# One channel tile of a 31-tap convolution moved from VectorE to GpSimd, and the branches in their natural order

**Profiler page.** The page is one execution under the profiler, slowest core; times in us unless marked ns, Lnnn a source line. Parts: engine busy times, 40 slices in busy tenths (PEclk is TensorE's granted clock), DMA queues, the critical chain, the costliest instruction groups (busy, mean ns, idle before and its releaser), DMA issues. The chain is left out here.

```text
span 2470.2 us, 40060 instructions
## 1 busy us (share of the span) xinstructions
PE 2431.5 (98%) x16270; PEld 2212.7 (90%) x16270; DVE 1537.1 (62%) x2151; ACT 1439.4 (58%) x1891; POOL 286.7 (12%) x336
## 2 busy tenths in 40 slices
PE   7999999999999999999899999999999999999999
PEld 7999999999999999998589999967777788999998
DVE  7656656767565867565567676642676433676664
ACT  7546466554466665567665564754765465654743
POOL 1001010110111010111001110110001111010100
PEclk9999999999999999999999999999999999999999
DMA  7657593684687585698136766974556888576855
GB/s 206 163 154 186 150 224 91 154 214 120 156 204 187 145 219 133 170 221 197 43 69 171 196 161 163 231 180 116 124 111 148 185 187 188 136 184 159 201 155 149
DMA packets 245030, 404.35 MB, mean 164 GB/s; under 512 B 12384, under 2 KB 170720, under 8 KB 244848
## 3 DMA queue, kind: packets, MB, share of 16 engines
q0 software_dynamic: 47808, 174.08, 38.0%
q1 hardware_dynamic: 197040, 227.72, 28.8%
HBM read 225.60 MB, written 2.10 MB: 92 GB/s over the span
## 5 line engine op out<-in xcount | busy, mean ns | idle before, releaser
L765 PE MATMUL ps<-xbH,wH 128*128 128x256 f32 (+1 forms) x2800 | 786.2, 281 | 2.4 <-DVE m L1884 1.2
L765 PE MATMUL ps<-xbL,wH 128*128 128x256 f32 (+1 forms) x2800 | 785.9, 281 | 0.0
L765 PE MATMUL ps<-xbH,wL 128*128 128x256 f32 (+1 forms) x2800 | 785.5, 281 | 0.0
L600 POOL DMA_DIRECT2D wL<-raw x332 | 286.5, 863 | 2156.3 <-ACT wL L1161 2128.0
L765 PEld LDWEIGHTS ps<-xbH,wH 128*128 128x128 f32 x2800 | 526.3, 188 | 4.2 <-issue 3.3
L765 PEld LDWEIGHTS ps<-xbL,wH 128*128 128x128 f32 x2800 | 525.8, 188 | 0.4
L765 PEld LDWEIGHTS ps<-xbH,wL 128*128 128x128 f32 x2800 | 525.9, 188 | 0.0
L1161 ACT ACTIVATE wL<-raw 128x1024 fp32r<-128x1024 f32 x332 | 350.3, 1055 | 226.2 <-PE ps L641 175.8
L1157 ACT ACTIVATE wH<-wS 128x1024 fp32r<-128x1024 f32 x200 | 212.7, 1063 | 423.4 <-DVE wS L1637 407.1
L1162 ACT ACTIVATE wH<-raw 128x1024 fp32r<-128x1024 f32 x375 | 393.1, 1048 | 76.8 <-PE ps L641 64.4
L641 PE MATMUL ps<-aH,wH 128*128 128x264 f32 (+1 forms) x1232 | 350.6, 331 | 7.9 <-issue 7.2
(11 more groups left out here) (290 smaller groups left out, 3177.6 us busy)
## 6 DMA issues: line engine op xcount, KB each, us to landing
wL<-raw POOLq DMA_DIRECT2D x332, 512.0 KB, 5.7
raw<-in_ffn_w_gate SPq DMA_DIRECT2D x88, 512.0 KB, 5.2
raw<-in_ffn_w_up SPq DMA_DIRECT2D x88, 512.0 KB, 5.7
raw<-in_ffn_w_down SPq DMA_DIRECT2D x88, 512.0 KB, 5.6
raw<-in_w_in SPq DMA_DIRECT2D x56, 512.0 KB, 4.2
raw<-in_w_ffn_in SPq DMA_DIRECT2D x44, 512.0 KB, 5.2
raw<-in_w_ffn_out SPq DMA_DIRECT2D x22, 512.0 KB, 5.1
raw<-in_w_o SPq DMA_DIRECT2D x12, 512.0 KB, 5.3
```

Source lines behind the costliest of these rows:

```text
L600: nc.gpsimd.dma_start(wL[:, u % RING, :], raw[:, UNITS[u].raw % RAW, :], accum_op=ALU.add).then_inc(lo_in[u % RING], 16)
L765: ins = nc.tensor.matmul(ps[:, 2 * s + j, 0:TH], lhs, rhs, start=p in (1, 5, 2) and k == q == 0, stop=p in (2, 3, 4) and k == KP - 1 and q ...
```

**Timings so far.**

| | before |
|---|---|
| time, median of three runs | 2475.51 us (2472.3 to 2481.91) |
| the profiled execution: its time, its span | 2472.3 us, 2470.2 us |
| TensorE matmul busy | 2431.5 us (98%) |
| VectorE busy | 1537.1 us (62%) |
| ScalarE busy | 1439.4 us (58%) |
| GpSimd busy | 286.7 us (12%) |
| granted TensorE clock, mean | 0.998 |

**Reference program.**

```python
def causal_depthwise_conv(x, w):      # y[t,c] = sum_k w[k,c] * x[t-(W-1)+k, c]
    ...

def second_block(x, ...):
    u = rms_norm(x, mix_norm_g[l])
    proj = u @ w_in[l]
    q, k, v, cf_val, cf_gate, sc_x, sc_bg, sc_cg, gates = jnp.split(proj, SPLIT_IDX, axis=-1)
    ...
    o = stick_breaking_attention(q, k, v).transpose(0, 2, 1, 3).reshape(b, s, W_ATTN)   # 8 heads
    y_a = o @ w_attn_out[l]

    hb = cf_val * jax.nn.sigmoid(cf_gate)
    hb = causal_depthwise_conv(hb, conf_dw_w[l]) + conf_dw_b[l]      # 31 taps, 512 channels
    hb = jax.nn.silu(layer_norm(hb, conf_ln_g[l], conf_ln_b[l]))
    y_b = hb @ w_conf_out[l]

    hc = sc_bg * causal_depthwise_conv(sc_cg * sc_x, sc_conv_w[l])   # 3 taps
    y_c = hc @ w_sc_out[l]

    g = jax.nn.sigmoid(gates.reshape(b, s, N_BRANCH, D_MODEL) + gate_b[l])
    merged = g[:, :, 0] * y_a + g[:, :, 1] * y_b + g[:, :, 2] * y_c
    x = x + merged @ w_o[l]
    ...                                                              # feed-forward
```

**Patch.** GpSimd computes channel tile 0 of the long convolution, each tap a multiplication and an addition, two taps after each of its weight DMAs from the first unit of `sc` on. VectorE computes tiles 1 to 3, one after another, with none after a head's logits, seven after its sums and ten after its values, instead of 2, 4 and 4. The layer norm moves beside the first branch, and the branches run in the order attention, long convolution, short convolution. The high and low parts of the short convolution are made within the layer norm's last step. Some SBUF areas are placed anew.

```diff
@@ -45,7 +45,7 @@
 CW = 512
 CT = CW // P
 CONV, SCW = 31, 3
-BRANCHES = (0, 2, 1)
+POOL_PACE = 2
 RING = 5
 RAW = 6
 UW = 1024
...
@@ -600,6 +603,29 @@
                     nc.gpsimd.dma_start(wL[:, u % RING, :], raw[:, UNITS[u].raw % RAW, :],
                                         accum_op=ALU.add).then_inc(lo_in[u % RING], 16)
 
+            def taps(a, b):
+
+                for tap in range(a, b):
+                    wt = gcol("conf_dw_w_2", tap * CT)
+                    if tap == 0:
+                        pool.wait_ge(dve_done, at("dve", "hb0"))
+                        nc.gpsimd.tensor_scalar(conv[:, 0, :], hb[:, 0, 0:SEQ], wt, gcol("conf_dw_b_2", 0),
+                                                ALU.mult, ALU.add).then_inc(taps_done, 1)
+                    else:
+                        pool.wait_ge(taps_done, tap_count(tap - 1))
+                        nc.gpsimd.tensor_scalar(tapped, hb[:, 0, tap:tap + SEQ], wt, None,
+                                                ALU.mult).then_inc(taps_done, 1)
+                        pool.wait_ge(taps_done, tap_count(tap) - 1)
+                        nc.gpsimd.tensor_tensor(conv[:, 0, :], tapped, conv[:, 0, :],
+                                                ALU.add).then_inc(taps_done, 1)
+
+            u, n = POOL_FROM, 0
+            lows(u)
+            while n < CONV:
+                u += 1
+                lows(u)
+                taps(n, min(n + POOL_PACE, CONV))
+                n += POOL_PACE
             lows(NUNITS)
 
 
...
@@ -1104,10 +1130,11 @@
                                           (inner[b][0][:, k, :], inner[b][1][:, k, :]),
                                           k == 0, k == CT - 1)
                         done(ins, f"y{b}:{2 * p + e}")
-                    if turn == 1 and p == 0:
+                    if b == 0 and p == 0:
+                        pe.wait_ge(taps_done, tap_count(CONV - 1))
                         stats("st:mean", group("st:mean"), [conv[:, c, :] for c in range(CT)], ones,
                               f"conv{CONV - 1}:{CT - 1}")
-                    if turn == 1 and p == 1:
+                    if b == 0 and p == 1:
                         stats("st:lnv", group("st:lnv"), [ss[:, 0:SEQ]], ones, f"ss:ln:{CT - 1}")
             count[0] = 0
             for p in range(4):
...
@@ -1553,10 +1580,11 @@
                            f"hbn{c}")
                         act.wait_ge(act_done, at("act", f"hbn{c}"))
                         fn(nc.scalar.activation(hbH[:, c, :], hbn[:, c % 2, 0:SEQ], ACT.Copy), f"hbh{c}")
-
-            for turn, b in enumerate(BRANCHES):
+                        fn(nc.scalar.activation(hcH[:, c, :], hcr[:, c, :], ACT.Copy), f"hch{c}")
+
+            for b in range(3):
                 for p in range(4):
-                    j = (turn * 4 + p) * 3
+                    j = (b * 4 + p) * 3
                     after("br", j, f"gate{b}:u{U0['br'] + j}")
                     after("br", j + 1, f"gate{b}:{2 * p + 1}")
                     for e in range(2):
@@ -1565,15 +1593,11 @@
                         fn(nc.scalar.activation(t2[:, e, 0:SEQ], t1[:, e, 0:SEQ], ACT.Sigmoid,
                                                 bias=gcol("gate_b_2", b * KD + d)), f"sig{b}:{d}")
                     after("br", j + 2, f"y{b}:{2 * p + 1}")
-                    if turn == 2:
+                    if b == 2:
                         for d in (2 * p, 2 * p + 1):
                             on_dve(f"mg:{d}")
                             fn(nc.scalar.activation(mgH[:, d, :], merged[:, d, :], ACT.Copy), f"mgh:{d}")
-                    if turn == 0:
-                        on_dve(f"hcr{p}")
-                        on_dve(f"conv{CONV - 1}:0")
-                        fn(nc.scalar.activation(hcH[:, p, :], hcr[:, p, :], ACT.Copy), f"hch{p}")
-                    elif turn == 1:
+                    if b == 0:
                         layer_norm(p + 1)
             for p in range(4):
                 after("wo2", 2 * p, f"wo2:u{U0['wo2'] + 2 * p}")
@@ -2194,7 +2218,7 @@
                 own()
 
 
-            tap_order = [(tap, 2 * half + e) for half in range(CT // 2) for tap in range(CONV) for e in range(2)]
+            tap_order = [(tap, c) for c in range(1, CT) for tap in range(CONV)]
             tap_done, inputs = [0], [0]
 
             def taps(n):
...
@@ -2290,6 +2313,7 @@
                     taps(ahead[since])
                     if e == f == 1:
                         behind = (what, n)
+            taps(CONV * CT)
 
 
             def layer_norm(p):
@@ -2312,18 +2336,18 @@
                                 on_act(f"hbn{c - 2}")
                             do(V.tensor_tensor(lnt[:, c % 2, 0:SEQ], conv[:, c, :], rl[:, 0:SEQ], ALU.mult), f"ln:{c}")
                         if c:
-                            on_act(f"hbh{c - 1}")
+                            on_act(f"hch{c - 1}")
                             do(V.tensor_tensor(hbL[:, c - 1, :], hbn[:, (c - 1) % 2, 0:SEQ], f32(hbH[:, c - 1, :]),
                                                ALU.subtract), f"hbl{c - 1}")
-
-
-            for turn, b in enumerate(BRANCHES):
+                            do(V.tensor_tensor(hcL[:, c - 1, :], hcr[:, c - 1, :], f32(hcH[:, c - 1, :]),
+                                               ALU.subtract), f"hcl{c - 1}")
+
+
+            for b in range(3):
                 for p in range(4):
                     own()
                     for e in range(2):
                         scaled(t1[:, e, 0:SEQ], f"gate{b}:{2 * p + e}", SEQ)
-                    if turn == 0:
-                        taps(6)
                     for e in range(2):
                         d = 2 * p + e
                         name = f"y{b}:{d}"
@@ -2335,16 +2359,12 @@
                             do(V.tensor_tensor(m[:, e, 0:SEQ], slot(name, SEQ), t2[:, e, 0:SEQ], ALU.mult), "rd:" + name)
                             own()
                             do(V.tensor_tensor(merged[:, d, :], merged[:, d, :], m[:, e, 0:SEQ], ALU.add),
-                               *([f"mg:{d}"] if turn == 2 else []))
-                        if turn == 2:
+                               *([f"mg:{d}"] if b == 2 else []))
+                        if b == 2:
                             on_act(f"mgh:{d}")
-                            do(V.tensor_tensor(merged_low(d), merged[:, d, :], f32(mgH[:, d, :]), ALU.subtract),
+                            do(V.tensor_tensor(mgL[:, d, :], merged[:, d, :], f32(mgH[:, d, :]), ALU.subtract),
                                f"mgl{d}")
-                    if turn == 0:
-                        taps(6 if p < 3 else CONV * CT)
-                        on_act(f"hch{p}")
-                        do(V.tensor_tensor(hcL[:, p, :], hcr[:, p, :], f32(hcH[:, p, :]), ALU.subtract), f"hcl{p}")
-                    elif turn == 1:
+                    if b == 0:
                         layer_norm(p + 1)
             for d in range(KD):
                 on_pe(f"wo2:{d}")
```

More of the change, by code:

```diff
@@ L205, with tap_count @@
     SLOT_ADDS.append((SLOT_ADDS[_u - RING] if _u >= RING else 0) + (_unit.raw is not None and _u not in BY_DVE))
+POOL_FROM = U0["sc"]
+def tap_count(tap):
+    return 2 * tap + 1
 def landed(r):
@@ L355, in program @@
         zc = zk + 2 * CT * SEQ * 4
-        hb = place("hb", [P, CT, hbw], F32, za + (2 * CT * SEQ - CT * hbw) * 4)
+        hb = place("hb", [P, CT, hbw], F32, za)
         xc = place("xc", [P, 2, scw], F32, z1 + 6 * T1 * 4)
         tri = [sum(SEQ - i * P for i in range(j)) for j in range(NT + 1)]
-        spls = place("spls", [P, tri[NT]], F32, za)
-        assert CT * hbw + tri[NT] <= 2 * CT * SEQ
-        assert CT * SEQ <= 2 * CT * SEQ - 2 * hbw
+        spls = place("spls", [P, tri[NT]], F32, za + CT * hbw * 4)
+        tapped = place("tapped", [P, SEQ], F32, za + (CT * hbw + tri[NT]) * 4)[:, :]
+        assert CT * hbw + tri[NT] + SEQ <= 2 * CT * SEQ
         v2 = place("v2", [P, NT, CW], F32, zs)
@@ L376, in program @@
         o2H = place("o2H", [P, CT, SEQ], F32R, zk + CT * SEQ * 4)
-        hbH = place("hbH", [P, CT, SEQ], F32R, zk)
-        hbL = place("hbL", [P, CT, SEQ], F32R, zk + CT * SEQ * 4)
-        hcH = place("hcH", [P, CT, SEQ], F32R, za)
+        hbH = place("hbH", [P, CT, SEQ], F32R, za)
+        hbL = place("hbL", [P, CT, SEQ], F32R, za + CT * SEQ * 4)
+        hcH = place("hcH", [P, CT, SEQ], F32R, zc)
         hcL = place("hcL", [P, CT, SEQ], F32R, zc + CT * SEQ * 4)
@@ L385, in program @@
         mgH = place("mgH", [P, KD, SEQ], F32R, za)
[L386 to L390, removed]
+        mgL = place("mgL", [P, KD, SEQ], F32R, zk)
         zt = place("zt", [P, NT + 1, D], F32, zx + 2 * xbytes[T1])
@@ L459, in program @@
         act_done = sem("act_done")
+        taps_done = sem("taps_done")
         s_x = [sem(f"x_in{k}") for k in range(0, KD, 2)]
@@ L572, in _ @@
                     load_pair(SEC[s] + 2 * p * P)
-            for b in BRANCHES:
```

(13 more changed lines are left out.)

**After the run.** The edit cost 0.87% of the run time.

| | before | after |
|---|---|---|
| time, median (lowest to highest) | 2474.36 us (2472.3 to 2481.91) | 2500.39 us (2496.05 to 2502.16) |
| the profiled execution: time, span | 2472.3, 2470.2 us | 2490.05, 2488.1 us |
| VectorE, GpSimd busy | 1537.1, 286.7 us | 1558.2, 383.7 us |

The ratio is 1.0087, with an interval of 1.0069 to 1.0104: slower, by less than one per cent. It rests on more executions than the table has (eighteen of the kernel after), so it is not the quotient of the two medians. VectorE, from which work was taken, is busy longer.

What follows compares the result with a forecast made beforehand. TensorE was taken to bound the stretch where the change acts. 1 to 2 us won and some 3 lost to a VectorE held up by GpSimd turned 2475.5 us into about 1.5 more, 2477 us, range 2470 to 2494.

Steps and rivals of the forecast that it cites:

- what bounds the stretch of the attention heads: Where the change acts, TensorE bounds: idle 0.9 and 0.3 us of 40 from 1800 to 1880 us, then never.
- how little there was to win: In that stretch no matmul is removed; only small TensorE waits can be won, 1 or 2 us.
- late weight DMAs: GpSimd's queue, two taps behind each weight DMA: weights run several units ahead, so a DMA 4 us late is absorbed.
- the moved layer norm: VectorE's remaining 93 taps end before the branches start, so the layer norm can move into the first branch.
- the price of the two engines meeting: VectorE held up by GpSimd while both work: some 3 us lost.
- its strongest rival: Exclusive SBUF lock: 31 taps hold VectorE 38 to 60 us, `spls` 3 us late in six heads; 2494 us; slower 0.27.
- Its test: The lock case set VectorE's hold of 38 to 60 us against some 40 us idle in 150.
- a GpSimd tap of some 2 us: GpSimd behind weight DMAs: a tap estimated from VectorE's 0.54 and 0.68 us nearly doubled, fitting idle gaps of 2.25 to 11.77.
- the room in front of the copy: After a head's sums, seven taps instead of four, 2.2 us more, before a copy where VectorE sat idle 4.15 us.

**Why the prediction was wrong.**

It forecast 2477 us, 2470 to 2494, most likely no change. Measured were 2500.39 us, a ratio of 1.0087 (1.0069 to 1.0104).

**Right: what bounds the stretch of the attention heads, and how little there was to win.** TensorE was idle only 1.2 us in 80 there, and no matmul went away. With GpSimd reduced to one tap, so that VectorE kept its 93 taps and had its relief for nothing, the kernel took the time of the kernel before (ratio 1.0001, 0.9981 to 1.0021); the stretch of six heads shrank by 1.1 us, from 141.98 to 140.85, where 1 to 2 us had been forecast.

**Right: late weight DMAs and the moved layer norm cost nothing.** The prediction held that a weight DMA 4 us late would be absorbed, and that the layer norm would fit beside the first branch. With GpSimd kept as busy by memsets instead of taps (106 us in the stretch against 107), the ratio was 0.9991 (0.9969 to 1.0013). The 42 weight DMAs behind the heads take 235.04 us before and 235.03 after.

**Wrong: the price of the two engines meeting, put at some 3 us without a working.** This is the step that failed, and the main cause of the outcome: GpSimd's multiplications and additions read SBUF, and VectorE's operations with two SBUF inputs are held up by them. VectorE's tap went from 742 to 1039 ns, and its operations with an input in PSUM did not change (682 to 689 ns). Against the run with one GpSimd tap, VectorE was busy 34.1 us more in the stretch (144.54 against 110.42), some 2 us of it two taps that fall into the stretch besides, and more than the 23 us of taps that were taken from it in all. It had no idle time left in front of the first six of the stretch's seven copies of a head's values, where it had 1.1 to 5.4 us before. It handed these copies over late, for which TensorE waited up to 6.5 us. TensorE's waits in the six heads rose from 1.2 to 13.8 us, the granted clock of the stretch fell from 1.00 to 0.98, and the stretch took 158.58 us instead of 141.98. Added to the kernel before, with nothing else changed, the same kinds of GpSimd work gave 158.31 us in the stretch and a ratio of 1.0095 (1.0058 to 1.0131). Memsets, which read nothing, gave none of it.

The prediction named this as its strongest rival, at 2494 us and a chance of 0.27 for slower. The mechanism was right, VectorE held up and TensorE waiting for it. The size of the hold was 34 us, below the 38 to 60 that it gave. Its test, the hold against VectorE's idle time over the whole stretch, is not what decides. In the kernel before with GpSimd's work added, the hold was 30.0 us against 39.9 idle and fitted, and the loss was the same, as idle time in front of one copy does not make up for lateness at the next hand-over. Its time was too low by 6 us: it counted waits of 3 us in each of six heads, 18 us, all for `spls` (the input of a head's sums), and the range's upper end was laid on that time instead of behind it. Measured were 13.8 us of waits, 11.1 of them for the next head's input (`qpad`) and up to 6.5 in one head, and 4.0 us more of TensorE's busy time at a lower clock, which it had at nothing.

The Trainium skill (SBUF — State Buffer, Who interferes with whom) says that VectorE instructions with two SBUF inputs contend with GpSimd instructions that read SBUF and not with those that only write, and that whoever is first blocks the other fully. The trace agrees on which operations meet. On the full block it agrees for GpSimd's additions: a tap of 1.67 us that starts 0.4 us behind one ends 0.54 us after it. It does not for the multiplications: a tap that started 0.49 us behind one took 1.06 us and ended 0.34 us before it.

**Wrong: a GpSimd tap of some 2 us.** The working took VectorE's 0.54 and 0.68 us nearly doubled, which is up to 2.4 rather than 2. A tap took 3.35 us, 1.86 for the multiplication and 1.49 for the addition. Most of this is GpSimd's own time: a multiplication took 1.85 us with VectorE idle beside it, and an addition 1.09 beside VectorE's copy from PSUM and a memset. So the additions are held up by VectorE, and the multiplications, with a median of 1.86 us, hardly are. Two taps still fitted behind most weight DMAs, so this did no harm through GpSimd's queue, but it lengthened the time in which VectorE is held up.

**Wrong: the room in front of the copy.** Three taps more, 2.2 us, were set against 4.15 us of idle time in front of the copy. That was the room of one head. The head before it, in which VectorE also has six operations of the short convolution in front of the copy, had 1.10 us, and there the longest wait arose: its seven taps took 7.6 us and started late. Even with one GpSimd tap TensorE waited 0.8 us at that copy. But the place was not the cause of the loss: with VectorE's taps placed 2, 4 and 4 again the waits for `qpad` fell from 11.1 to 4.2 us and those for `spls` rose from 2.7 to 9.8, at a ratio of 1.0078 (1.0047 to 1.0110).

What stays open: the stretch explains 16.6 us, 0.67%, and the ratio's interval begins at 0.69%. In the profiled executions the part ahead of the change, the same work in all kernels, differed by up to 14.0 us (the 221st weight DMA started between 1662.76 and 1676.73 us), so the further microseconds may be chance. That they are was not shown.

**What to carry to other kernels.**

Before elementwise work is moved from VectorE to GpSimd, list the VectorE operations that will run at the same time: here those with two SBUF inputs were held up while GpSimd read SBUF (a tap took 1.06 us beside its multiplications and 1.65 beside its additions, instead of 0.75), and those with an input in PSUM were not. Set the time they lose, here 34 us, against the time taken over, here 23 us. Then set it against VectorE's idle time in front of each single result that TensorE waits for, and look at the head with the least of it, here 1.1 us. The sum over the stretch misleads: 30.0 us more work against 39.9 idle cost as much time. VectorE was off the critical path here: its relief alone won nothing that the time shows (a ratio of 1.0001 with one GpSimd tap), and its new load put it on the path.

**What the runs showed of the hardware that was not expected.**

Memsets on GpSimd leave VectorE's taps alone (747 ns), but slow its `TENSOR_SCALAR` from SBUF to SBUF, which has one SBUF tile as input. Count and minimum/median/maximum in ns, in the kernel before and beside the memsets:

```profile
L2237 DVE TENSOR_SCALAR m<-xc,gains x4: 482/485/487, 1802.0 to 1860.7; 128x512 f32<-128x512 f32 x4
```
```profile
L2258 DVE TENSOR_SCALAR m<-xc,gains x4: 821/862/1559, 1811.0 to 1871.5; 128x512 f32<-128x512 f32 x4
```

So the two kinds of VectorE operation meet GpSimd differently: memsets, which only write, slow the second kind and not the first. With four such operations in the stretch this cost little: 141.60 us with the memsets against 140.85 with one GpSimd tap.
